# Splitting the merge-gate projection of a hybrid decoder between two attention stages

## The edit

`EARLY = 16` gate units stay in the prompt attention, now two quarters in each step, and 8 (`LATE`) move to the samples' stage: the first after the transposes of the compressed probabilities, the second ahead of the loop over selected blocks, the others two quarters in each turn of that loop. The gate units now multiply the activations that carry no factor; VectorE multiplies each result by the factor, kept in a buffer, as it reads it from PSUM. For the early units ScalarE then applies tanh in place. For the late ones the result goes to DRAM without tanh, which ScalarE applies after it is read back in the merge stage. GpSimd makes the high parts of seven weights, six of them late ones. The ring's buffers no longer serve as staging, and weights are loaded three units further ahead. SyncE stores each late unit, and loads a weight, between two of its gathers. 14 instead of 20 convolution taps come ahead of the loop.

```diff
@@ -53,6 +53,7 @@
...
 GATES = U_OUT - U_MG
+EARLY = 16
...
@@ -269,7 +270,8 @@
...
                 e.wait_ge(unit_done, v - 1)
-            e.copy(w_hi[:, v % 2, :], w_raw[:, v % RING, :]).then_inc(whi_ready, 1)
+            dst, src = w_hi[:, v % 2, :], w_raw[:, v % RING, :]
+            (e.copy(dst, src) if e is nc.scalar else e.tensor_copy(dst, src)).then_inc(whi_ready, 1)
...
@@ -485,7 +487,7 @@
...
                             A["w_in"][L:L + 1, :, COL_NG:COL_NG + P].rearrange("o (k p) n -> p (o k) n", p=P)).then_inc(ng_l, 16)
-                load_units(e, v0 + RING + 4, v0 + U_MG + 1)
+                load_units(e, v0 + RING + 4, v0 + U_MG + 4)
...
@@ -916,21 +918,8 @@
...
                 cmp2, ck_ready, cv_ready = (sem(n) for n in ("cmp2", "ck_ready", "cv_ready"))
-                rn_bc, rn_t, rn_hi, rn_lo = (sem(n) for n in ("rn_bc", "rn_t", "rn_hi", "rn_lo"))
+                rn_bc = sem("rn_bc")
                 N0 = S["norm0"]
-                act_n = at(f"act_n{L}", [P, KC, TOK], F32, offset=act_lo_at)
-                def whole_high(e, lo, hi):
-                    for c in range(lo, hi):
-                        e.wait_ge(rn_t, c + 1)
-                        e.copy(act_hi[:, c, :], act_n[:, c, :]).then_inc(rn_hi, 1)
-                def whole_low(e, lo, hi):
-                    for c in range(lo, hi):
-                        e.wait_ge(rn_hi, c + 1)
-                        e.tensor_tensor(act_lo[:, c, :], act_n[:, c, :], act_hi[:, c, :].bitcast(F32), ALU.subtract).then_inc(rn_lo, 1)
...
@@ -965,10 +954,8 @@
...
                             e.copy(second[g * 64:(g + 1) * 64, :, 0:NCH], src[64:128, :, g, :]).then_inc(half2, 1)
-                        whole_high(e, 0, 4)
                         e.wait_ge(pre, 1)
                         e.activation(thp[:], first[:, :, 0:NCH], ACT.Tanh, scale=0.5).then_inc(thd, 1)
-                        whole_high(e, 4, KC)
                         e.wait_ge(cmp2, 1)
...
@@ -978,8 +965,7 @@
...
                         e.wait_ge(rn_bc, 1)
-                        for c in range(KC):
-                            e.scalar_tensor_tensor(act_n[:, c, :], xT[:, c, :], N0.gain(c), N0.bc, ALU.mult, ALU.mult).then_inc(rn_t, 1)
+                        e.tensor_copy(S["factor"][:], N0.bc)
                         e.wait_ge(comp, 1)
...
@@ -988,11 +974,9 @@
...
                                         cbias[:].rearrange("p (k o) -> p k o", o=1).broadcast_to([P, 2, NCH]), ALU.add).then_inc(pre, 1)
-                        whole_low(e, 0, 2)
                         e.wait_ge(thd, 1)
                         e.scalar_tensor_tensor(pairs[:, 0, 0:2, :], thp[:], 1.0, first[:, :, 0:NCH], ALU.add, ALU.mult).then_inc(hid, 1)
-                        whole_low(e, 2, KC)
                         e.wait_ge(cmp2, 1)
...
@@ -1012,8 +996,8 @@
...
                     "logit", "lg_read", "expd", "ptr", "ptr_used", "pv", "o_read"))
-                probs, ptc_used, gate_half, gate_ev = sem("probs"), sem("ptc_used"), sem("gate_half"), sem("gate_ev")
-                NG, GSLOT, EACH = GATES, 4, 3
+                probs, ptc_used, gate_half, gate_read, gate_ev = (sem(n) for n in ("probs", "ptc_used", "gate_half", "gate_read", "gate_ev"))
+                NG, GSLOT, EACH = EARLY, 4, 2
                 g_out = [sem(f"g_out{i}") for i in range(GSLOT)]
...
@@ -1043,7 +1027,7 @@
...
                             e.dma_start(toep_h[:, g, :], toep_dram.ap()[g * HPG]).then_inc(toep_l[g], 16)
-                        load_units(e, vg + 1, vg + 6)
+                        load_units(e, vg + 4, vg + 6)
                         for n in range(NSTEP):
...
@@ -1051,7 +1035,7 @@
...
                                     e.dma_start(gate_dram.ap()[u], gate_slot(u)).then_inc(g_out[u % GSLOT], 16)
-                                    if u + 6 <= NG:
+                                    if u + 6 <= NG + 3:
                                         load_units(e, vg + u + 6, vg + u + 7)
...
@@ -1107,7 +1091,7 @@
...
                             if late == 0 and u:
-                                e.wait_ge(gate_ev, 2 * u + h - 1)
+                                e.wait_ge(gate_read, 2 * u + h - 1)
                             for k in range(4 * late, 4 * late + 4):
...
@@ -1219,11 +1172,54 @@
...
                                 half = slice(h * HALF, (h + 1) * HALF)
-                                e.activation(gate_slot(u)[:, half], pg[:, 1, h, 0:HALF], ACT.Tanh, scale=0.5).then_inc(gate_ev, 1)
-                                if h == 1 and u + 2 <= NG:
+                                e.tensor_tensor(gate_slot(u)[:, half], pg[:, 1, h, 0:HALF], S["factor"][:, half], ALU.mult).then_inc(gate_read, 1)
+                        read(0)
+                        normalise(0)
+                        split_lo(e, vg + 1)
+                        for n in range(NSTEP):
+                            copy(n)
+                            if n + 1 < NSTEP:
+                                read(n + 1)
+                            gate_take(n)
+                            for j in finished(n):
+                                if j % 4 == 3:
+                                    split_lo(e, vg + j // 4 + 2) if j // 4 + 2 <= NG + 1 else None
+                            if n + 1 < NSTEP:
+                                normalise(n + 1)
+                            keep(n)
+                    @block.scalar
+                    def _(e):
+                        def exps(n):
+                            i, g, t, s, r, w, nc_ = step(n)
+                            e.wait_ge(lg_read, n + 1)
+                            for b in range(2):
+                                e.activation(s_lg[:, s, b, 0:w], s_lg[:, s, b, 0:w], ACT.Exp, bias=nmx[:, s, b:b + 1], accum_out=den[:, s, 1 + b:2 + b])
+                            e.activation(s_cm[:, s, 0:nc_], s_cm[:, s, 0:nc_], ACT.Exp, bias=nmx[:, s, 2:3], accum_out=den[:, s, 0:1]).then_inc(expd, 1)
+                        def copy(n):
+                            i, g, t, s, r, w, nc_ = step(n)
+                            e.wait_ge(ptr, n + 1)
+                            if n >= 2:
+                                e.wait_ge(pv, n - 1)
+                            e.copy(pT[:, s, 0, 0:w], pn[:, 0, 0:w]).then_inc(ptr_used, 1)
+                            e.copy(pTc[0:nc_, s, :], pa[1][0:nc_, 0:P]).then_inc(ptc_used, 1)
+                        def gates(n):
+                            for j in finished(n):
+                                u, part = divmod(j, 4)
+                                h, late = divmod(part, 2)
+                                if late == 0:
+                                    continue
+                                half = slice(h * HALF, (h + 1) * HALF)
+                                e.wait_ge(gate_read, 2 * u + h + 1)
+                                e.activation(gate_slot(u)[:, half], gate_slot(u)[:, half], ACT.Tanh, scale=0.5).then_inc(gate_ev, 1)
+                                if h == 1 and u + 2 <= NG + 1:
                                     split_hi(e, vg + u + 2)
+                        exps(0)
                         split_hi(e, vg + 1)
-                        exps(0)
                         for n in range(NSTEP):
...
@@ -1242,25 +1238,28 @@
...
                 place = (4, 5, 6, 7, 0, 1, 2, 3)
-                stag = [w_raw[:, 1 + i // 2, (i % 2) * 512:(i % 2 + 1) * 512] for i in range(4)]
+                wstag = at(f"wstag{L}", [P, 4, 512], F32, offset=x_at + 2 * REGION * 4)
                 cv_at = (nc.sbuf_base + 31) // 32 * 32
...
                 qpad = sb(scope, "qpad", [P, NB, 64])
-                page_row = sb(scope, "page_row", [1, 2 * P], I32)
+                lc_at = (nc.sbuf_base + 31) // 32 * 32
                 lc = sb(scope, "lc", [64, 2 * P])
...
                 pwT = sb(scope, "pwT", [P, 4, 64])
+                assert nc.sbuf_base >= lc_at + 4 * TOK * 2 - 64
+                stag = at(f"stag{L}", [P, 2, 512], F32, offset=lc_at)
                 pgrp = sb(scope, "pgrp", [P, 2, 16])
...
@@ -1293,7 +1292,7 @@
...
                     "yc_ready", "mean_c", "xc_ready", "sqc", "var_c", "msc", "rc", "dgcc", "rbc", "xn", "vc", "thv", "swished"))
-                TAPS, PRE_TAPS, TAPS_EACH = 2 * CC, 20, 4
+                TAPS, PRE_TAPS, TAPS_EACH = 2 * CC, 14, 4
...
@@ -1311,6 +1310,22 @@
...
                 NQ = 4
+                vl = L * U_END + U_MG + EARLY
+                LATE = GATES - EARLY
+                late_half, late_read = sem("late_half"), sem("late_read")
+                late_out = [sem(f"late_out{i}") for i in range(2)]
+                def late_slot(u):
+                    return w_raw[:, (vl + u) % RING, 0:TOK]
+                def spill_late(e, u):
+                    e.wait_ge(late_read, 2 * u + 2)
+                    e.dma_start(gate_dram.ap()[EARLY + u], late_slot(u)).then_inc(late_out[u % 2], 16)
+                def late_spilled(e, u):
+                    e.wait_ge(late_out[u % 2], 16 * (u // 2 + 1))
...
```

(98 more changed lines are left out.)

11 lines of the change are left out of this document (2 added, 9 removed).

## The program it belongs to

```python
def rms_norm(x, g):
    y = x * lax.rsqrt(jnp.mean(x * x, axis=-1, keepdims=True) + RMS_EPS)
    return y * g

def mixer_block(h, lp, rel_bias, past):          # h = rms_norm(x, g[0])
    z = h @ lp['w_in']                           # one combined input projection
    q, kv, ng, a, c, mg = jnp.split(z, SPLITS, axis=-1)      # mg: 3 * D_MODEL columns
    ...
    o_nsa = nsa_attention(q, ...)                # compressed, selected and window branches
    ...
    gm = jax.nn.sigmoid(mg.reshape(B, T, 3, D_MODEL))
    merged = (gm[:, :, 0] * (o_nsa @ lp['w_nsa_out'])
              + gm[:, :, 1] * ((a_b * y_a) @ lp['w_a_out'])
              + gm[:, :, 2] * (y_c @ lp['w_c_out']))
    return merged @ lp['w_o'], ...

def decoder_layer(x, mem_kv, past, lp, rel_bias):
    g = lp['norm_g']
    mix, st = mixer_block(rms_norm(x, g[0]), lp, rel_bias, past)
    x = x + rms_norm(mix, g[1])
    x = x + rms_norm(cross_attention(rms_norm(x, g[2]), mem_kv, lp['w_xq'], lp['w_xo']), g[3])
    x = x + rms_norm(swiglu(rms_norm(x, g[4]), lp['w_ffn_in'], lp['w_ffn_out']), g[5])
    return x, st
```

## Where the time went without the edit

| | |
|---|---|
| median of 3 runs | 3373.09 us (3364.11 to 3376.91) |
| profiled execution | 3371.37 us, span 3369.6 us |
| TensorE (PE) busy | 2907.3 us, 86% |
| VectorE (DVE) busy | 1607.7 us, 48% |
| ScalarE (ACT) busy | 967.5 us, 29% |
| GpSimd (POOL) busy | 166.5 us, 5% |
| mean granted TensorE clock | 0.871 |

### One profiled run, no edit

The page is one execution under the profiler, slowest core; times in us unless marked ns, Lnnn a source line. Parts: engine busy times, 40 slices in busy tenths (PEclk is TensorE's granted clock), DMA queues, the critical chain, the costliest instruction groups (busy, mean ns, idle before and its releaser), DMA issues. The chain is left out here.

```text
span 3369.6 us, 51618 instructions
## 1 busy us (share of the span) xinstructions
PE 2907.3 (86%) x20048; PEld 2635.0 (78%) x20048; DVE 1607.7 (48%) x3284; ACT 967.5 (29%) x2085; POOL 166.5 (5%) x118
## 2 busy tenths in 40 slices
PE   5979997996787697999989799979877967799997
PEld 3977786874587687999989687768646967799997
DVE  3344444777464314554243544457674542345523
ACT  1123333550033113222221333346301321322221
POOL 1000000000002002000020000000000120200001
PEclk8979998996588757999989699989856976699998
DMA  5322223652262302333332322155333440123331
GB/s 157 99 97 83 73 67 100 184 181 48 48 177 81 125 10 66 94 88 91 92 82 57 126 82 73 45 176 176 114 72 105 128 150 13 50 71 93 93 92 55
DMA packets 491015, 321.50 MB, mean 95 GB/s; under 512 B 112214, under 2 KB 464796, under 8 KB 490244
## 3 DMA queue, kind: packets, MB, share of 16 engines
q1 hardware_dynamic: 456212, 310.32, 30.9%
q10 hardware_dynamic: 34560, 7.88, 1.1%
HBM read 294.63 MB, written 32.33 MB: 97 GB/s over the span
## 5 line engine op out<-in xcount | busy, mean ns | idle before, releaser
L279 DVE TENSOR_TENSOR w_lo<-w_raw,w_hi 128x1024 fp32r<-128x1024 f32 x296 | 368.7, 1247 | 569.7 <-ACT w_hi L272 569.7
L307 PE MATMUL pg<-act_hi,w_lo 128*128 128x260 f32 x2304 | 483.4, 292 | 72.2 <-DVE act_lo L398 46.7
L307 PE MATMUL pg<-act_hi,w_hi 128*128 128x260 f32 x2304 | 477.2, 290 | 0.0
L307 PE MATMUL pg<-act_lo,w_hi 128*128 128x260 f32 x2304 | 477.2, 290 | 0.0
L272 ACT CAST w_hi<-w_raw 128x1024 fp32r<-128x1024 f32 x296 | 308.9, 1044 | 448.5 <-PE pg L307 349.2
L307 PEld LDWEIGHTS pg<-act_hi,w_lo 128*128 128x128 f32 x2304 | 367.6, 195 | 81.2 <-DVE w_lo L279 36.7
L307 PEld LDWEIGHTS pg<-act_hi,w_hi 128*128 128x128 f32 x2304 | 369.1, 196 | 0.0
L307 PEld LDWEIGHTS pg<-act_lo,w_hi 128*128 128x128 f32 x2304 | 368.3, 196 | 0.0
L1329 DVE COPY pair<-pg 64x256 f32<-64x256 f32 x512 | 218.4, 427 | 113.9 <-PE pg L1425 61.9
L1425 PE MATMUL pg<-pair,w 128*128 128x256 f32 x1024 | 264.6, 381 | 0.0
L1114 PE MATMUL pg<-act_hi,w_lo 128*128 128x260 f32 x768 | 233.5, 304 | 9.3 <-ACT z L1222 9.3
(11 more groups left out here) (437 smaller groups left out, 4734.5 us busy)
## 6 DMA issues: line engine op xcount, KB each, us to landing
ring<-in_cache_kv SPq DMA_DIRECT2D x512, 128.0 KB, 2.3
w_raw<-in_w_ffn_in SPq DMA_DIRECT2D x88, 512.0 KB, 3.8
w_raw<-in_w_in SPq DMA_DIRECT2D x80, 512.0 KB, 3.9
cmem<-in_cache_mem SPq DMA_DIRECT2D x16, 1024.0 KB, 13.2
w_raw<-in_w_ffn_out SPq DMA_DIRECT2D x32, 512.0 KB, 3.9
gate_scratch<-z SPq DMA_DIRECT2D x48, 260.0 KB, 2.0
G<-gate_scratch SPq DMA_DIRECT2D x48, 260.0 KB, 5.4
win<-in_cache_win SPq DMA_DIRECT2D x16, 512.0 KB, 5.4
```

What stands on the lines that cost most here:

```text
L279: e.tensor_tensor(w_lo[:, v % 2, :], w_raw[:, v % RING, :], w_hi[:, v % 2, :].bitcast(F32), ALU.subtract).then_inc(w_ready, 1)
L307: mm = e.matmul(pg[:, ts, h, 0:wd], w[:, v % 2, wk], x[:, k0 + k, at:at + wd], start=first and k == 0 and n == 0, stop=last and k == kn - ...
```

## Timing with the edit

The edit hardly moved the run time (-0.32%).

| | before | after |
|---|---|---|
| median | 3372.34 us (3363.48 to 3380.47, 17 runs) | 3362.18 us (3357.29 to 3365.27, 17 runs) |
| ratio to before | | 0.9968, 95% interval [0.9961, 0.9975] |
| span of the profiled execution | 3369.6 us | 3360.0 us |
| TensorE busy | 2907.3 us | 2919.6 us |
| mean granted clock | 0.871 | 0.875 |

A forecast was written before the change was run, and what follows sets the result against it. TensorE was taken to fill the prompt attention (280.1 of 306 us), SyncE's issue of 120 transfers to pace the gathered part. Each layer -23 - 2 + 13 - 2 = -14, for two -28: 3345 us, range 3305 to 3405.

The forecast's parts named there:

- The prompt attention: Prompt attention: eight units leaving free 46 us of TensorE work, of which 22 to 25 us per layer return; -23 entered.
- The gathered part: Gathered part: returning units delay each layer 5 us if dense matmuls raise the clock, 30 or more if not; 13 taken.
- SyncE's stalls: Gathered part: SyncE waits for unit reads between its gathers, so a late unit stalls the transfers; no separate size given.
- The merge: Merge stage: earlier weight loads give about 2 us back in each layer.
- The compression stage: Compression stage: the dropped rescaling of the activations gives 2 us more for each layer.

## Review

### Why the prediction missed the size of the gain

The main cause of the measured outcome: taking eight of 24 gate units out of the prompt attention gives 31 us in each layer, and putting them into the gathered part costs 26 us in the first and 30 us in the second layer, and 4 to 6 us more in the merge. The forecast had -23, +13 and -2 there. Over both layers the stages that the move touches add up to 2 us more than before (-61.9 in the prompt attention, +55.7 in the gathered part, +9.6 in the merge, -1.6 between them): the move pays for itself and no more. The gain of 10 us is what stands beside it, 7.6 us in the two compression stages and 3.7 us ahead of the first of them. The 3.7 us are not shown to come from the change: kernels with the same code there reach that point 3 us apart. With all 24 units left in the prompt attention and the rest of the change in place, the kernel took 3368.39 us, and compared with that run the prompt attention, the gathered part and the merge of both layers together came out only 1 us shorter with the move.

The measured 3362.18 us lie inside the forecast's 3305 to 3405 us, but that bears the working out in part only: the prompt attention gave 8 us more in each layer than the forecast had, the gathered part cost 13 and 17 us more, the merge 6 and 8 us more, and these misses offset one another in part.

**The prompt attention: near in its sum, short for the start.** The prediction held that the softmax chain would keep nearly half of the 46 us of matmuls, 22 to 25 us coming back (its steps as counted add up to 25.6; 23 was entered). Between the first and the last step's transposes the time fell from 282.9 to 257.7 us, 25.2 us. It missed that the start was bound in another way. Before, ScalarE's first high half waited 8.92 us for a weight that the stage itself had to load, with the first exponentials behind it; after, three units lie ready and the exponentials go first:

```profile
253.47 1.04 ACT L272 CAST w_hi<-w_raw 128x1024 fp32r<-128x1024 f32 x1 [8.92 <-DMA w_raw<-in_w_in]
256.52 0.40 ACT L1197 ACTIVATE s_lg<-s_lg,nmx 128x128 f32<-128x128 f32 x1 [2.00 <-DVE nmx L1152]
```

From the first load of the bias to the first transposes it took 12.5 us, now 6.4: 6.1 us that the sum left out. The first step behind that start was slow before, too:

```profile
259.00:271.60 12.60, 12.60 (x51) 10.88 (x52) 3.92 (x16) 3.38 (x11) 0.00 (x0) 0.52 0.22 67
```

It took 12.6 us at a granted clock of 0.52 in the kernel before. Now the first step takes 5.7 us. So 7 of the 25 us, too, come from the first step, and the later steps, which the forecast of 22 to 25 us had meant, gave 18: eight periods of 35.9 us became 33.9 in six of them and 31.1 in two. That the 25.2 us meet the forecast is partly luck. Most of the start is not the move's: with all 24 units in place and the rest of the change, the first transposes came after 7.3 us and the first step took 8.4 us.

**Why the steps gave no more: shown by a reordering.** In every second step a weight's halves stand between the maxima and the scaling of the logits. In one of two such steps TensorE now idles 2.37 us where it had idled 0.60, and in six of eight periods the next step then runs at a granted clock near 0.69 and takes 11.1 instead of 8.3 us; in the other two it stays at 1.00 behind the same wait, and what decides between them is open. With VectorE's scaling put ahead of the low half, and nothing else changed, the wait is gone, the granted clock of the stage is 0.99 instead of 0.91, the stage takes 238 us instead of 272, and the kernel 3293.42 us, 2.4% less than before the change. The prediction saw the chain, but not that an idle stretch made longer also takes the clock with it. The Trainium skill, page "TensorE: Matmul & The Clock Gate", section "What's actually happening", says that "the default state is throttled, and activity releases the throttle". The trace agrees in these six periods: 1.00 in the stretch ahead, 0.69 behind the 2.37 us without work.

**The gathered part: the step that failed.** The prediction gave 5 us of delay if the dense matmuls raised the clock, 30 or more if they did not, and took 13. The clock did rise: 0.97 in the first turns of the loop, 0.73 and 0.79 in the next two stretches, where it had been 0.52 to 0.59. The delay was 26 and 30 us all the same. The sum counted the room of engines that are idle on average (TensorE 79 of 113 us), not the order of one turn. TensorE works in program order: a unit ahead of the loop costs its 7.4 us, and two quarters stand in each of twelve turns whether or not that turn has room. VectorE had no room at the start: it is busy 26.6 of the 28.5 us up to the first maxima, with a read of 0.42 us and a low half of 1.23 us just ahead of them. With the late units cut to one matmul for each twelve the part took 167.6 and 166.8 us instead of 178.2 and 183.2: 11 and 16 us of the growth go with TensorE's matmuls. (The 183.2 us are high for their code: with only the prompt attention reordered the part took 178.2 us, which makes the 16 us 11.) The granted clock of the part fell from 0.72 to 0.57 with them, so this is what they cost beyond what the higher clock gave back. The other 14 to 15 us stay without them. The traces show VectorE's added work and SyncE's longer issue (122 us) beside them; how these share the rest was not separated. One part of VectorE's work that no run tested is the six convolution taps that were put from ahead of the loop into its last turns: about 5.9 us in a stretch that grew by 6.1 us, while ahead of the loop VectorE now waits 4.57 and 7.02 us for TensorE:

```profile
766.62 0.23 DVE L1774 COPY o_cw<-pg 128x64 f32<-128x64 f32 x1 [4.57 <-PE pg L1536]
...
775.03 0.69 DVE L1839 COPY stag<-pg 128x512 f32<-128x512 f32 x1 [7.02 <-PE pg L1547]
```

**SyncE's stalls: real, and not what bound.** The prediction named late units that hold up SyncE's gathers. They do grow from 107.4 to 127.5 us, of which 5.0 us are one wait for a unit's read and most of the rest the issue of stores and loads. But with all stores and loads moved behind the last gather SyncE took 107.2 us again and the part 177.9 and 177.5 us. ScalarE's gathers grow too, from 108.8 to 133.7 us, and this is nearly all waiting for the three maxima. With its exponentials placed later they took 108.6 us, and the part stayed at 180.3 and 174.8 us. With the late quarters placed in TensorE's waits for the probabilities, 8.4 us of those waits went and 6.7 us of waits for gathered blocks came: 178.0 and 179.6 us. So the likeliest reading is that several paths of about the same length run beside each other in this loop: of the four things taken out or moved alone, only the matmuls gave time back. No run took out two at once.

**The merge: wrong sign.** Earlier weight loads were to give 2 us; the stage took 3.6 and 6.0 us more. The tanh of the read-back gates, 0.62 us, now stands on ScalarE between two things that TensorE needs, the high half of the merged block and that of the next weight, in seven of eight turns. The kernel after, and then the kernel before:

```profile
941.96 0.64 ACT L455 ACTIVATE op_h<-G 128x520 fp32r<-128x520 f32 x1 [4.64 <-DVE G L1912]
942.50 0.62 ACT L1959 ACTIVATE G<-G 128x520 f32<-128x520 f32 x1
943.03 1.04 ACT L274 CAST w_hi<-w_raw 128x1024 fp32r<-128x1024 f32 x1
```

```profile
951.98 1.04 ACT L272 CAST w_hi<-w_raw 128x1024 fp32r<-128x1024 f32 x1
957.66 0.64 ACT L453 ACTIVATE op_h<-G 128x520 fp32r<-128x520 f32 x1 [4.64 <-DVE G L1843]
958.20 1.04 ACT L272 CAST w_hi<-w_raw 128x1024 fp32r<-128x1024 f32 x1
```

A turn takes 6.75 us (936.28 to 943.03) where it took 6.22 (951.98 to 958.20). Without late units and their tanh the stage took 168.0 and 168.1 us, 4 us less in each layer, although the weights were loaded early there, too. So the earlier loads gave nothing that shows (before: 168.3 and 165.7 us).

**The compression stage: right in its cause, short in its size.** Two us were forecast in each layer for the dropped rescaling, 3.8 measured; the stage took 13.1 or 13.2 us in every profile of a kernel without the rescaling. With no unit moved the kernel took 3368.39 us, ratio 0.9975 [0.9958, 0.9993]: 0.25% of the 0.32% that the whole change gives. The interval is wide, but the stages tell the same: this stage's 7.6 us in two layers are most of what was gained.

### What to carry to other kernels

Before filler is moved, look at both ends turn by turn: time that leaves a stage comes back only from the steps whose filler is longer than their chain, and an engine with idle time on average has none in the turn whose result all others wait for. Where a side task stands inside a chain (here a weight's low half between maxima and scaling), put it behind the chain first: that reordering alone took 69 us off the kernel, seven times the 10 us of the whole change (it was not run on the kernel before). When one path of a loop is cut and nothing moves, look for a second of the same length before the theory is dropped or kept.

### What the hardware showed that was not expected

- An idle stretch of 2.37 us ahead of a step was followed in six of eight periods of the first layer and in five of the second by a step at a granted clock of 0.69 instead of 1.00, 2.8 us longer for the same 51 matmuls. With all units in the stage and the rest of the change, a wait of 1.04 us was followed in ten of sixteen periods by a step at 0.83, 1.5 us longer. Before the change, behind waits of 0.54 and 0.60 us, the steps of each period ran at 1.00. The length of the one wait does not settle it, as the same wait came with and without the slow step. At the start of the stage before the change, the first step ran 51 matmuls at 0.52 in 12.6 us.
- With the same number of matmuls, TensorE's busy time in a stage fell from 246.7 to 228.3 us when its waits went away: busy time is not a measure of work where the clock differs.
